# Hybrid decoder step on eight cores: V's row joined and its value copied and spread at other places, and V waiting tile by tile

**Profile.** The page is one execution under the profiler, slowest core; times in us unless marked ns, Lnnn a source line. Parts: engine busy times, 40 slices in busy tenths (PEclk is TensorE's granted clock), DMA queues, the critical chain, the costliest instruction groups (busy, mean ns, idle before and its releaser), DMA issues.

```text
span 289.2 us, 6357 instructions; the slowest of 8 cores (285.6 to 289.2 us)
## 1 busy us (share of the span) xinstructions
PE 278.2 (96%) x2726; PEld 168.1 (58%) x2726; DVE 196.8 (68%) x275; ACT 107.7 (37%) x182; POOL 42.5 (15%) x78
## 2 busy tenths in 40 slices
PE   8699999999999979899999999999999999999993
PEld 8699987333568845576594843643333343445551
DVE  0476803989985687999977259977955259894313
ACT  2568032889422286520618442150000144310022
POOL 0378006404020050101000000045000000000000
PEclk9998899988899998998999998998888899888897
DMA  6999999999999999999996574999999999999701
GB/s 146 275 349 324 307 273 319 228 345 340 338 312 307 343 328 331 343 359 317 341 315 242 219 261 152 308 331 313 310 361 339 337 346 314 311 302 341 290 2 37
DMA packets 21060, 84.28 MB, mean 291 GB/s; under 512 B 2636, under 2 KB 2680, under 8 KB 18984
## 3 DMA queue, kind: packets, MB, share of 16 engines
q1 hardware_dynamic: 17768, 73.57, 78.1%
q0 software_dynamic: 3184, 10.18, 11.0%
q10 hardware_dynamic: 80, 0.13, 0.1%
HBM read 82.75 MB, written 1.12 MB: 290 GB/s over the span
## 4 chain that ended last, share of the span: by engine, by line
PE 78%; DMA 17%; DVE 2%; issue 1%; ACT 1%; SPq 0%; DVEq 0%; ACTq 0%
PE ps L803 35%; PE ps L791 21%; PE ps L811 13%; DMA raw<-in_w_V 10%; DMA raw<-in_w_MK 4%; DMA ra<-in_xt 3%; PE ps L1215 1%; PE ps L1083 1%; PE ps L1060 1%; PE ps L1167 1%; PE ps L1310 1%; PE ps L850 0%; DVE mkv L1394 0%; DVE early L1394 0%; DVE ra L1394 0%
## 5 line engine op out<-in xcount | busy, mean ns | idle before, releaser
L803 PE MATMUL ps<-raw,xo 128*32 128x512 f32 (+1 forms) x576 | 74.9, 619 | 0.7 <-ACT mkv L667 0.7
L1394 DVE SCALAR_TENSOR_TENSOR ra<-raw,xs,ra 128x1024 f32<-128x1024 f32 x32 | 41.1, 1283 | 7.1 <-DMA raw<-in_w_GC 4.7
L803 PE MATMUL ps<-raw,turned 128*32 128x256 f32 (+1 forms) x384 | 35.9, 504 | 0.0
L803 PEld LDWEIGHTS ps<-raw,xo 128*32 128x32 f32 x576 | 17.0, 114 | 23.1 <-issue 18.4
L791 PE MATMUL ps<-mem_lo,w_hi 128*128 128x256 f32 x72 | 22.6, 313 | 0.2 <-DVE w_lo L1543 0.2
L1394 DVE SCALAR_TENSOR_TENSOR early<-raw,xs,early 128x1024 f32<-128x1024 f32 x14 | 18.0, 1284 | 6.4 <-DMA raw<-in_w_V 5.6
L803 PEld LDWEIGHTS ps<-raw,turned 128*32 128x32 f32 x384 | 13.2, 119 | 15.3 <-issue 8.5
L1359 DVE TENSOR_TENSOR w_lo<-raw,w_hi 128x1024 fp32r<-128x1024 f32 x12 | 14.6, 1220 | 10.6 <-ACT w_hi L470 10.6
L791 PE MATMUL ps<-mem_hi,w_lo 128*128 128x256 f32 x72 | 20.9, 290 | 0.0
L791 PE MATMUL ps<-mem_hi,w_hi 128*128 128x256 f32 x72 | 20.9, 290 | 0.0
L803 PE MATMUL ps<-raw,mkv 128*32 128x256 f32 (+1 forms) x320 | 19.6, 391 | 0.6 <-ACT mkv L537 0.6
(11 more groups left out here) (329 smaller groups left out, 483.1 us busy)
## 6 DMA issues: line engine op xcount, KB each, us to landing
raw<-in_w_BZ SPq DMA_DIRECT2D x4, 1024.0 KB, 36.0
raw<-in_w_CQ SPq DMA_DIRECT2D x4, 1024.0 KB, 17.3
raw<-in_w_CZ SPq DMA_DIRECT2D x4, 1024.0 KB, 17.1
raw<-in_w_V SPq DMA_DIRECT2D x4, 1024.0 KB, 25.1
raw<-in_w_GB SPq DMA_DIRECT2D x4, 1024.0 KB, 13.6
raw<-in_w_AZ SPq DMA_DIRECT2D x4, 1024.0 KB, 12.2
raw<-in_w_MK SPq DMA_DIRECT2D x4, 1024.0 KB, 11.3
raw<-in_w_AU SPq DMA_DIRECT2D x4, 1024.0 KB, 8.6
```

Of the source, the lines that this page charges most:

```text
L803: ins = MM(ps[r0:r0 + REP, b, cols], left[half][:, part * REP:(part + 1) * REP], right[half], start=start, stop=stop, skip_group_check=True)
L1394: V.scalar_tensor_tensor(out=sums, in0=w, scalar=x, in1=sums, op0=ALU.mult, op1=ALU.add).then_inc(row_summed, 1)
```

**Timings so far.**

| what | before |
|---|---|
| three runs, us | 289.02, 299.47, 302.86 (median 299.47) |
| profiled execution, us | 291.03 (span of the slowest core 289.2) |
| spans of the eight cores, us | 285.6 to 289.2, granted clock 0.904 to 0.921 |
| busy: TensorE, VectorE, ScalarE, GpSimd | 96%, 68%, 37%, 15% |
| DMA | 84.28 MB, mean 291 GB/s |
| matmuls that join V's row (L811), us | 0.72 |
| ScalarE's copies behind V: rows (L663), state (L664), value (L667), us | 0.58, 0.27, 0.46 |
| memory's norms on TensorE (L1153, two of its matmuls), spreading of the value (L1167), us | 0.81, 2.00 |

**Task.**

```python
h = rmsnorm(x, g_norm)                                  # x (512, 1024) prompt, (8, 1, 1024) sample
a_u, a_v, a_z, b_q, b_k, b_v, b_gd, b_z, c_q, c_z, gl = split_proj(h, w_in)
# A) chunked gMLP: out_a = gelu(a_u) * spatial_mix(layernorm(gelu(a_v))) * silu(a_z)
# B) gated linear attention, 4 heads, dk 128, dv 256
q, k, v, g = gla_prep(b_q, b_k, b_v, b_gd, w_g_up, b_g)
o, S = gla_chunked(q, k, v, g)                          # prompt; the sample: S = exp(g) S0 + k v, o = q S
out_b = rmsnorm(o, gn_g) * silu(b_z)
# C) cross-attention into 256 memory rows
mk, mv = split(rmsnorm(mem, g_mem) @ w_mem_kv)          # prompt; the sample reads a cache
out_c = softmax(c_q @ mk.T / 16) @ mv * silu(c_z)
x = x + (sum_i sigmoid(gl_i + b_gate_i) * (out_i @ w_branch_i)) @ w_out
y = rmsnorm(x, g_final)
```

**Patch.** The row of V is joined behind V's own unit 7, not behind GB's unit 0. On ScalarE the squares of the memory move from V's unit 4 to V's unit 7, behind the copies of V's rows, state and value; the value's copy moves from GB's unit 0 to V's unit 7, and the state's copy waits in addition for `bias_parts`. The roots of the memory's norms move from AZ's unit 0 to unit 1. On TensorE `spread_value` and `memory_norms` change places (AZ's units 0 and 1). V's unit n waits for max(n + 1, 5) of the eight copies of `um`, where unit 0 waited for all eight.

```diff
-JOINED = {("CQ", 1): "BZ", ("V", 1): "CZ", ("GB", 0): "V", ("AZ", 7): "GB", ...}
+JOINED = {("CQ", 1): "BZ", ("V", 1): "CZ", ("V", 7): "V", ("AZ", 7): "GB", ...}
...
-                if name == "V" and n == 4:
+                if name == "V" and n == 7:
+
+                    act.wait_ge(unit_done, AT["V", 7] + 1)
+                    A(o_rows[:, 0:HALF], ps[:, 0, :], ACT.Copy).then_inc(pair_free[0], 1)
+                    act.wait_ge(sem("bias_parts"), 1)
+                    A(st_sb, ps[:, 4, 0:P], ACT.Copy).then_inc(sem("st_ready"), 1)
+                if name == "V" and n == 7:
+                    act.wait_ge(rows_joined, ROW_SUMMED.index("V") + 1)
+                    A(value_row, ps[:, 1, 0:BV], ACT.Copy, scale=smp_r).then_inc(pair_free[0], 1)
                     act.wait_ge(sem("mem_lo"), KT)
                     act.wait_ge(sem("mem_hi"), KT)
                     A(mraw, mraw, ACT.Square).then_inc(sem("mem_sq"), 1)
-                if name == "V" and n == 7:
-
-                    act.wait_ge(unit_done, AT["V", 7] + 1)
-                    A(o_rows[:, 0:HALF], ps[:, 0, :], ACT.Copy).then_inc(pair_free[0], 1)
-                    A(st_sb, ps[:, 4, 0:P], ACT.Copy).then_inc(sem("st_ready"), 1)
-                if name == "GB" and n == 0:
-                    act.wait_ge(rows_joined, ROW_SUMMED.index("V") + 1)
-                    A(value_row, ps[:, 1, 0:BV], ACT.Copy, scale=smp_r).then_inc(pair_free[0], 1)
-                if name == "AZ" and n == 0:
+                if name == "AZ" and n == 1:
                     act.wait_ge(sem("mss_done"), 1)
...
                 if name == "AZ" and n == 0:
+                    spread_value()
+                if name == "AZ" and n == 1:
                     memory_norms()
-                if name == "AZ" and n == 1:
-                    spread_value()
...
-                if (name, n) == ("V", 0):
-                    pe.wait_ge(sem("u_read"), KT)
+                if name == "V":
+                    pe.wait_ge(sem("u_read"), max(n + 1, 5))
```

More of the change, by code:

```diff
@@ L101 @@
     ROW_UNITS += [AT[unit] for unit in SUMS_BEHIND.get(_unit, ())]
-JOINED = {("CQ", 1): "BZ", ("V", 1): "CZ", ("GB", 0): "V", ("AZ", 7): "GB", ("MK", 6): "AZ", ("PB", 7): "AU", ("AV", 0): "PB", ("GC", 7): "AV", ("GA", 0): "GC", ("PC", 0): "GA", ("PA", 4): "PC"}
+JOINED = {("CQ", 1): "BZ", ("V", 1): "CZ", ("V", 7): "V", ("AZ", 7): "GB", ("MK", 6): "AZ", ("PB", 7): "AU", ("AV", 0): "PB", ("GC", 7): "AV", ("GA", 0): "GC", ("PC", 0): "GA", ("PA", 4): "PC"}
 GATES = {"GA": 0, "GB": 1, "GC": 2}
```

**After the run.** New time over old: 1.0256, so slower.

| | before | after |
|---|---|---|
| median of 20 runs, us | 298.46 (288.68 to 307.95) | 299.57 (295.42 to 307.21) |
| ratio after / before | | 1.0256, 95% interval 1.0185 to 1.0327 |
| profiled execution, span of its slowest core, us | 289.2 | 296.9 |
| DMA over that span | 291 GB/s | 284 GB/s |

The medians are of all runs, most of which took 296 to 303 us with either kernel, and that hides the difference. By the ratio the kernel is slower by 2.6%.

What follows compares the result with a forecast made beforehand. TensorE, busy 96% of the span, was taken as the bound. Late squares add 2.2 us through VectorE's chain, the clock may return part, leaving +1.5 us: 301.0 us against 299.47 us, range 289.5 to 304.5 us.

Steps and rivals of the forecast that it cites:

- 0.7 us wait for the value's copy: TensorE's wait before AZ, behind MK's first split on ScalarE; the change was to remove its 0.7 us.
- wait tile by tile: TensorE's 0.6 us wait before V; not gained, as an earlier V only lengthens the 0.9 us wait for CZ's row.
- late squares: Squares on ScalarE wait for V's end, row join and three copies: start near 115.1 us, not 112.87, 2.2 us later.
- VectorE's chain: VectorE works without a gap from 114.82 us to MK's unit 2 split, passing 2.2 us on, to about 134.7 us.
- neither repeated nor regained: Behind MK's unit 2 VectorE's next splits are early enough by 1.6 us or more, so the 2.2 us delay stays.
- the size of the delay, 2.2 us: Delay of the squares behind V, passed through VectorE's chain to MK's unit 2, whatever TensorE gained before: 2.2 us.
- the granted clock may return part: After the idle time the granted clock (0.904) may return part of the +2.2 us, leaving +1.5 us.
- TensorE's 96% busy time: Over the span TensorE is busy 96% and taken as the bound, idling only three times around V.

**Why the prediction was wrong: the direction held, the size did not.**

The prediction was a slowdown of 0.5% (1.5 us), with 0.89 on "within 2%". Measured were 2.6% (ratio 1.0256, 1.0185 to 1.0327) and, in a second comparison, 2.2% (1.0135 to 1.0305).

**The main cause.** The memory's squares moved behind V's end, and with them VectorE's sum of the squares and the unbroken chain of row sums and weight splits behind it, which frees the slots of the weight loads and lets TensorE start MK's unit 2 (MK is the block behind V whose weights VectorE and ScalarE split). With the squares alone put back at V's unit 4 the whole rest of the change took 1.0004 times the time of before (0.9956 to 1.0052); with the squares alone moved the kernel of before took 1.0163 times (1.0077 to 1.0250).

**Where it was right.** The 0.7 us wait for the value's copy went. The wait tile by tile gave nothing (1.0005, 0.9946 to 1.0063), since TensorE waits next for the row of CZ; near full clock (a mean granted clock over 0.96) for 1.4 to 6.7 us. The late squares were named as the cost, and VectorE's chain as what carries it to MK's unit 2: forecast at 134.7 us, found at 134.90 us on the slowest core of the profiled execution, with 1.43 us of waiting ahead of it. Part of that closeness is luck, as V ended 0.45 us later there. Counted from V's end the unit started at 18.6 us before and 20.6 us after, so the delay there was 2.0 us where 2.2 us were forecast. As forecast it was neither repeated nor regained as far as the next block's loads: the first load of AU came 2.0 us later from V's end too (21.3 and 23.3 us).

**Where it failed, first step: the size of the delay, 2.2 us.** It was read from one execution, with mean clocks of 0.904 to 0.921, and taken for every execution. With the change, VectorE's sum is tied to V's end: it starts 3.0 us behind it on every core. With the squares early it is not tied to V but to VectorE's own work: on cores on which TensorE waits for CZ's row, the sum starts 9.6 us behind the matmuls that join this row, behind V's unit 1. The delay is then what TensorE takes from this join to V's end, less 6.6 us, and that goes by the clock. On the core of the prediction TensorE took 8.6 us (clock 1.00, later 0.81), which gives 2.0 us. In the kernel of before with only V's wait changed, near full clock, TensorE waited 1.4 to 6.7 us ahead of the join, and behind waits of 3.4 us and more, on seven of eight cores, the clock fell to about 0.5 and V took longer. These are core 2, with a wait of 1.4 us and a clock of 1.00, and core 3, with one of 4.9 us:

```profile
99.42 0.64 PE L811 MATMUL ps<-mkv,ones 128*32 128x256 f32 x8 [1.38 <-DVE mkv L1394]
100.79 6.70 PE L803 MATMUL ps<-raw,mkv 128*32 128x256 f32 x144
109.05 1.95 DVE L1624 TENSOR_TENSOR ra<-ra 128x1024 f32<-128x1024 f32 x2 [1.64 <-ACT ra L659]
```

```profile
106.38 1.08 PE L811 MATMUL ps<-mkv,ones 128*32 128x256 f32 x8 [4.95 <-DVE mkv L1394]
108.87 8.13 PE L803 MATMUL ps<-raw,mkv 128*32 128x256 f32 x144
116.03 1.95 DVE L1624 TENSOR_TENSOR ra<-ra 128x1024 f32<-128x1024 f32 x2 [1.65 <-ACT ra L659]
```

The sum starts 1.56 us behind V's end on core 2 and 0.97 us ahead of it on core 3, so late squares delay it by 1.5 and 4.0 us. As the mean of eight cores near full clock it started at -0.11 us from V's end with the early squares and at 3.04 us with the change: 3.1 us. The first load of AU, a later weight block, moved by the same 3.1 us (20.19 to 23.33 us).

**Second step: "the granted clock may return part", put at -0.7 us.** Near full clock it took more instead. TensorE's wait for MK's unit 2 is 3.8 us there, and behind it the granted clock fell to 0.50 (1.2 instead of 2.4 GHz) for a few microseconds; with the early squares the wait was 0.2 to 1.3 us and the clock stayed at 1.00 behind it. The next stage of loads slipped further, from 3.1 us at AU's first load to 4.9 us at that of AV, a still later block (58.72 to 63.66 us). With TensorE multiplying ones during the wait the clock stayed at 1.00 and AV's load came 1.8 us earlier, so the drop costs 1.8 us of the 4.9 us, and the late chain 3.1 us. The Trainium skill, "TensorE: Matmul & The Clock Gate", section "HAM oscillation — how this bites in real kernels", says that a gap in TensorE's work makes the gate fall back to half rate; the trace agrees for this gap (1.00 ahead of it, 0.50 behind it).

Where the clock is low all along, the forecast was near. Cores at a mean clock of 0.88 to 0.905 took 295.4 and 295.0 us before and 296.8 and 295.9 us with the change, 1 to 1.5 us more, as forecast (+1.5 us); their clock around MK's unit 2 is 0.81 with and without the wait, and does not fall behind it. Cores over 0.96 took 285.6 and 285.9 us before and 291.0 and 290.7 us with the change, about 5 us more, and the comparison of 2.6% rests mostly on these.

**Third step: what bounds the kernel.** The prediction read it off TensorE's 96% busy time and counted no wait for weights. Near full clock the DMA engines are full in the last third: in the kernel of before with only V's wait changed, core 1 shows these stretches from 116 us on (columns: us, busy us and number of TensorE, its weight loads, VectorE, ScalarE and GpSimd, granted clock, DMA share, GB/s):

```profile
116.00:141.00 25.00, 24.66 (x214) 16.78 (x210) 24.16 (x26) 11.00 (x20) 2.31 (x4) 1.00 1.00 329
141.00:201.00 60.00, 58.51 (x549) 34.33 (x545) 46.37 (x67) 21.71 (x37) 7.23 (x14) 1.00 0.84 276
201.00:251.00 50.00, 47.83 (x502) 18.30 (x494) 38.47 (x46) 11.61 (x19) 1.18 (x2) 1.00 1.01 332
```

The DMA share is 1.01 in the last of them, and over the whole kernel TensorE waits 6 to 14 us for weight loads, depending on the core. With the change the same stretches of core 0 are:

```profile
116.00:141.00 25.00, 20.83 (x185) 13.88 (x178) 20.19 (x23) 8.74 (x11) 2.19 (x4) 0.97 0.89 295
141.00:201.00 60.00, 59.33 (x538) 36.49 (x540) 44.99 (x63) 25.23 (x45) 4.05 (x8) 0.99 0.76 263
201.00:251.00 50.00, 48.00 (x518) 19.10 (x514) 37.58 (x48) 11.20 (x19) 4.36 (x9) 1.00 1.00 326
```

The DMA engines have less to do ahead of the last stretch, because slots are freed late (0.89 and 0.76 instead of 1.00 and 0.84), and in the last stretch they are full again. The 4.9 us at AV's load are neither regained nor clearly increased: from AV's first load to the end it is 112.3 to 113.6 us, as the means of six profiled executions near full clock, two with early squares and four with late ones, and the mean spans are about 5 us apart. That the full DMA engines are what forbids a gain there is argued, not shown. The Trainium skill, "Trainium Kernel Development and Optimization", section "Performance Expectations", calls matmul busy time a bad metric for the distance to the limit, as matmuls are pipelined. Here TensorE is busy for 47.8 of 50 us in a stretch in which the DMA engines are full, which agrees in so far as busy time alone does not tell what sets the pace.

**What stays open.** With the squares delayed by another 1.9 us, AV's load came 1.7 us later, but the mean span of cores near full clock grew by only 0.4 to 0.7 us, and the ratio (1.0265) did not rise clearly over that of the change; where the rest was regained was not tried. The step from the squares moved alone (1.0163) to the whole change (1.0220 and 1.0256) is not resolved by the intervals; in mean spans it is about 2 us (288.8 against 291.0 and 290.7 us). Moved alone the squares leave at most 1.9 us instead of 3.8 us of waiting at MK's unit 2, because TensorE still waits 1.9 us for the value's copy before that. The slowest core, by which the kernel is measured, lost more than the mean: in executions with all cores near full clock it stood 3.1 us above the mean of the eight before and 4.3 to 4.7 us with the change, and no run says why.

**What to carry to other kernels.**

An instruction on a lightly used engine can be the head of a long chain on a busy one: before moving it behind an event, follow what it releases until an engine with idle time appears, and count slots of loads among what is released. Read the price at more than one granted clock: this change cost about 5 us near full clock and 1 to 1.5 us near 0.89, and the profile of the kernel before, at about 0.91, showed a busy TensorE and little of the waits for VectorE and for the loads. A wait that grows from one to four microseconds can cost more than its own length: here the clock fell behind it, which put 1.8 us on top at a later load.

**What the runs showed of the hardware.**

The drop of the granted clock needed no long wait. In the run with only the squares moved, five cores idled about 1.9 us ahead of MK's unit 2, and on four of them the granted clock reached 0.50 within the 4 us behind it (0.59 to 0.69 as the mean of these 4 us), while the fifth stayed at 1.00. All eight idled 1.9 us earlier for the value's copy, and on three of them the clock fell behind that. The kernel with waits of 0.2 to 1.3 us ahead of MK's unit 2 kept 1.00 there on all eight cores.

The price of one drop behind MK's unit 2 can be read without any ratio: near full clock it is 38.5 us from AU's first load to AV's on 26 of the 28 cores whose clock stayed at 1.00 behind that unit, and 39.9 to 41.1 us on the 20 on which it fell. The two others, at 39.9 us, are among the three whose clock had fallen behind the wait for the value's copy. With the clock at 0.81 throughout that distance is 44.2 us.

Filling the wait of 3.8 us with 24 small matmuls (2.94 us) kept the clock at 1.00 on all eight cores. Whether that pays on cores at a mean clock of 0.88 to 0.905, where the wait is 1.4 us, is doubtful: their spans averaged 298.2 us with the matmuls (16 spans), and 296.8 and 295.9 us without (40 and 11 spans).
